# Squares into an idle buffer, fixed banks and another order of norm steps in a two-layer decoder step

## The chip, the cores and the metric

The kernel runs on the eight cores of one Trainium2 chip. Every core takes one prompt sequence of 2048 tokens and 16 of the 128 sample tokens, with a full copy of the weights, and no core waits for another. The metric is the time of the slowest core in microseconds, as the median of several executions. Five engines work side by side on a core, each through its own written program: TensorE (PE, matmuls), VectorE (DVE), ScalarE (ACT), GpSimd (POOL, which here also issues the weight transfers) and SyncE (SP, which issues the other transfers). They meet only at semaphores.

## The reference

Two layers run over the prompt's and the samples' rows, each with four sub-layers around a residual x of 1024 columns:

```
x += 1/2 * postnorm(SwiGLU(prenorm(x)))                    # FFN1, 2816 wide
h  = prenorm(x);  z = h @ W_in, split into three groups
     A: short gated convolution, B: gated mix of 128-row chunks,
     C: gated unit -> 31-tap convolution -> LayerNorm -> swish
x += postnorm(concat(y_A, y_B, y_C) @ W_out)
x += 1/2 * postnorm(SwiGLU(prenorm(x)))                    # FFN2
x += postnorm(sigmoid(prenorm(x) @ W_g) * (p[i] @ W_p))    # per-layer input
```

Every norm is a root-mean-square norm over a row's 1024 columns. So each sub-layer ends with a norm of its output, an addition to x, and the norm of the next sub-layer's input: two sums of squares, two reciprocal roots and three multiply-and-add passes for each block of 128 rows.

## The kernel before

**Tiles and passes.** A core's tokens are cut into two tiles of 1024 rows: the first in groups of 512, 256 plus the 16 samples, and 256 rows, the second in two groups of 512. x of a tile stays on the chip as eight blocks of 128 rows. Pass 1 is the first tile in layer 0, pass 2 the first tile in layer 1, passes 3 and 4 the second tile in the two layers. A pass is FFN1, the in-projections and convolutions, the out-projection, FFN2 and the per-layer input. Matmuls take 512 columns, in bfloat16, into PSUM, whose eight banks are handed out from a pool (`P.banks`).

**A written order.** `make_plan` builds one list of units, `P.order`. Each of the five programs walks that list and issues its own instructions of each unit, so the order of the list is the order on every engine, and an engine that waits holds all that is behind it. Banks, the SCR buffers (`P.scr`) and the HTOK buffers (`P.ht`) come from queues, each entry with the events on which it becomes free.

**The norm steps.** For a block with its output in a pair of banks: `r1` squares the output on ACT (L1229), with the row sum, and takes the reciprocal root in two small steps on POOL (L1175, L1177). `a1` multiplies by that and the gain on DVE (L1350) and adds to x: all on DVE (npool 0), half on DVE (L1354) and half on POOL (npool 1), or all on POOL (npool 2; L1182). `r2` squares the new x on ACT (L1233), with POOL steps L1186 and L1188. `h2` writes the normalised rows HTOK on DVE (L1357), `tp` turns them with eight TensorE transposes (L1651), and ACT copies them out (L1236). The samples' steps are called `q1`, `s1`, `q2`, `s2` and `tps`; `s1` and `s2` hold a POOL part and a DVE part (L1361, L1363) in one unit.

In r1 the squares, which nobody reads, go to an SCR buffer, in r2 to the HTOK buffer that h2 fills later.

**FFN.** Gate and up matmuls run in 22 slices with ACT's silu (L1261) and DVE's product (L1344). The down matmuls do six blocks one by one (`dn`, 44 matmuls each), then the last two together (`dn2`, L1542). Behind dn(i) stands tp(i-2), then r1, a1, r2, h2 of block i. After dn2 come the last two transposes, the samples' `tps`, and r1 of the two late blocks a and b; their other steps are handed as `side` into the next stage.

**Per-layer input.** For block i, `ple` runs 16 gate matmuls z and 4 matmuls p, ACT's tanh of z (L1321) and DVE's product with p (L1491), which leaves its result in p's banks; then r1, a1, r2, h2. The four banks of a block come in pairs from the pool. The old order per block is:

```
ple(i), side, tp(i-4), r1(i-1), r2(i-2), a1(i-1), h2(i-2)
```

In layer 1 there is no r2 or h2 to do: x is stored (SP, L1092), and in the first tile the first norms of the next tile (`first2`), whose x is staged in the hidden buffer, follow from block 4 on, with their transposes (`turn2`). The whole addition is POOL's (npool 2), but for the last block of the last layer.

**Convolutions.** `lnC(si)` is the LayerNorm of group C for the rows of one group, `cvC` its convolution, `cvA(si)` the product of the other groups (L1440), `inU` the projection with gelu. lnC takes matmuls on squares of the convolution. In the first tile lnC(2) and cvA(2) stand ahead of the inU groups of the later row groups.

**Start.** The program loads x, issues two weight loads, takes the first norms of four blocks with their transposes, and then issues the remaining loads of the seven weight slots.

## Time and profile before

| what | value |
| --- | --- |
| median of three runs | 2742.81 us (2741.15 to 3149.31) |
| profiled execution | 2757.54 us |
| its span, on core 6 | 2755.5 us |
| spans of cores 0 to 5 | 2734.4 to 2737.9 us |
| PE busy | 2565.6 us, 93% |
| DVE, ACT, POOL busy | 35%, 31%, 26% |
| granted TensorE clock on core 6 | 0.970 |

A profile shows one execution on the slowest core. "Busy" is the share of the span in which an engine ran an instruction; it says nothing of what a wait costs, as stages differ. A row of the timeline gives the start, the length, the engine, the line of the kernel, what is written and read, how many instructions are drawn together, and in brackets how long the engine was idle before and which instruction released it. A granted clock of 1.00 is 2.4 GHz; the other level is 1.2 GHz, and a window's figure is the mean over both.

### The profile page before, as it was taken

Reading aid. Unit: us, or ns where it says so; the run is one execution under the profiler, and the core shown is the slowest. Engines: PE = TensorE matmul, PEld = TensorE weight load, DVE = VectorE, ACT = ScalarE, POOL = GpSimd, SP = SyncE. Lnnn points to the kernel's source line nnn. Section 1 sums busy time; section 2 is a strip of 40 time slices with the busy share of each in tenths; the row PEclk is TensorE's granted clock in tenths of the full one; section 3 lists DMA queues with packets and bytes.
Section 4 is the critical chain, followed back from the end, with each engine's and each line's share of the span. In section 5 each row is a group of like instructions: output and inputs, shape, how many; then the busy total and the mean of one; then the engine's idle time right before and its main releaser. Section 6 shows DMA issues by size and latency. Waiting matters only on the chain.

```text
span 2755.5 us, 42004 instructions; the slowest of 8 cores (2734.4 to 2755.5 us)
## 1 busy us (share of the span) xinstructions
PE 2565.6 (93%) x15482; PEld 1363.6 (49%) x15708; DVE 969.3 (35%) x1532; ACT 862.9 (31%) x1487; POOL 730.0 (26%) x1197
## 2 busy tenths in 40 slices
PE   6999989999699997899969999989998999989997
PEld 3664545664367555466424444444443444434443
DVE  2223463223522345522342123641244123471134
ACT  3123453113422244411242124431134113451123
POOL 2221432002613123400151212430125221440014
PEclk9999977999899999999989999999999999999998
DMA  9661824441745264255186435544417451644502
GB/s 197 100 89 24 128 33 80 70 78 26 114 80 86 35 113 71 58 85 85 29 193 151 81 54 85 93 77 77 70 31 123 77 88 24 110 76 86 90 16 84
DMA packets 110391, 224.86 MB, mean 82 GB/s; under 512 B 8144, under 2 KB 14064, under 8 KB 110160
## 3 DMA queue, kind: packets, MB, share of 16 engines
q0 software_dynamic: 93392, 178.89, 41.5%
q1 hardware_dynamic: 16800, 43.28, 5.1%
q8 instruction: 129, 2.11, 0.3%
q14 instruction: 70, 0.57, 0.1%
HBM read 392.32 MB, written 9.70 MB: 146 GB/s over the span
## 4 chain that ended last, share of the span: by engine, by line
PE 77%; POOL 7%; DVE 6%; issue 5%; ACT 4%; DMA 0%; POOLq 0%; DVEq 0%; ACTq 0%; SPq 0%
PE PS L855 51%; PE PS L1531 16%; PE PS L1542 5%; POOL X L1182 3%; DVE SCR L1350 3%; PE PS L1596 2%; PE PS L1651 2%; POOL SS L1177 1%; ACT HTOK L1233 1%; POOL RING L1142 1%; ACT SCR L1229 1%; DVE PS L1483 1%; DVE HTOK L1357 1%; ACT H L1236 1%; PE PS L1567 0%
## 5 line engine op out<-in xcount | busy, mean ns | idle before, releaser
L855 PE MATMUL PS<-H,RING 128*128 128x512 bf16 (+2 forms) x8045 | 1457.5, 342 | 10.7 <-ACT H L1236 2.9
L855 PEld LDWEIGHTS PS<-H,RING 128*128 128x128 bf16 x8160 | 805.7, 99 | 643.9 <-issue 54.4
L1344 DVE TENSOR_TENSOR HIDR<-SCR,PS 128x512 bf16<-128x512 f32 (+2 forms) x440 | 257.0, 584 | 922.0 <-PE PS L855 915.3
L1261 ACT ACTIVATE SCR<-PS 128x512 f32<-128x512 f32 (+2 forms) x440 | 226.3, 514 | 927.1 <-PE PS L855 919.8
L1531 PE MATMUL PS<-RING,HIDR 128*128 128x512 bf16 x2065 | 456.1, 379 | 3.0 <-issue 0.6
L1142 POOL DMA_DIRECT2D RING<-W x176 | 136.4, 778 | 1108.6 <-PE PS L855 1051.0
L1531 PEld LDWEIGHTS PS<-RING,HIDR 128*128 128x128 bf16 x2112 | 205.7, 98 | 243.5 <-issue 0.8
L1357 DVE SCALAR_TENSOR_TENSOR HTOK<-X,SS,GN 128x1024 bf16<-128x1024 f32 x120 | 188.5, 1571 | 175.6 <-POOL SS L1188 159.0
L1233 ACT ACTIVATE HTOK<-X 128x1024 bf16<-128x1024 f32 x120 | 126.7, 1056 | 289.0 <-DVE X L1354 203.0
L1236 ACT ACTIVATE H<-PS 128x1024 bf16<-128x1024 bf16 x128 | 130.0, 1022 | 269.6 <-PE PS L1651 269.2
L855 PE MATMUL PS<-RING,H 128*128 128x512 bf16 (+1 forms) x758 | 184.1, 397 | 26.8 <-DVE SCR L1350 7.1
L1350 DVE SCALAR_TENSOR_TENSOR PS<-PS,SS,GP 128x1024 f32<-128x1024 f32 x56 | 72.4, 1293 | 306.4 <-POOL SS L1177 306.4
L1182 POOL TENSOR_TENSOR X<-X,SCR 128x512 f32<-128x512 f32 (+1 forms) x72 | 151.7, 2108 | 93.0 <-DVE SCR L1350 88.8
L1229 ACT ACTIVATE SCR<-PS 128x1024 bf16<-128x1024 f32 x128 | 130.4, 1021 | 138.9 <-PE PS L1531 107.2
L1651 PE MATMUL PS<-CST,HTOK 128*128 128x128 bf16 x1024 | 82.2, 228 | 91.2 <-DVE HTOK L1357 45.8
L1542 PE MATMUL PS<-RING,HIDR 128*128 128x512 bf16 x688 | 151.6, 379 | 0.9
L1175 POOL TENSOR_SCALAR SS<-SS 128x1 f32<-128x1 f32 x128 | 45.3, 354 | 366.3 <-ACT SCR L1229 363.4
L855 PEld LDWEIGHTS PS<-RING,H 128*128 128x128 bf16 (+1 forms) x784 | 77.0, 101 | 124.3 <-issue 47.0
L1651 PEld LDWEIGHTS PS<-CST,HTOK 128*128 128x128 bf16 x1024 | 68.4, 102 | 127.6 <-issue 112.4
L855 PE MATMUL PS<-RING,HIDR 128*128 128x512 bf16 x496 | 121.2, 401 | 5.0 <-ACT HIDR L1317 2.9
L1542 PEld LDWEIGHTS PS<-RING,HIDR 128*128 128x128 bf16 x704 | 68.8, 98 | 81.1
L1186 POOL TENSOR_SCALAR SS<-SS 128x1 f32<-128x1 f32 x128 | 34.2, 267 | 265.3 <-ACT HTOK L1233 261.3
(128 smaller groups left out, 1447.4 us busy)
## 6 DMA issues: line engine op xcount, KB each, us to landing
RING<-W POOLq DMA_DIRECT2D x156, 1024.0 KB, 10.4
X<-x SPq DMA_DIRECT2D x16, 512.0 KB, 12.1
GN<-GROW SPq DMA_DIRECT2D x16, 512.0 KB, 6.7
y<-X SPq DMA_DIRECT2D x16, 512.0 KB, 2.8
GP<-GROW SPq DMA_DIRECT2D x12, 512.0 KB, 9.3
RING<-W POOLq DMA_DIRECT2D x12, 512.0 KB, 7.7
RING<-W POOLq DMA_DIRECT2D x8, 768.0 KB, 9.5
HIDR<-x SPq DMA_DIRECT2D x2, 2048.0 KB, 12.2
```

The costliest lines, as they stand in the source:

```text
L855: ins = e.matmul(out, lhsT, rhs, start=i == 0, stop=i == len(terms) - 1)
L1142: e.dma_start(out=RING[u["slot"]][:, 0:size].rearrange("p (c f) -> p c f", f=1024), in_=Wd[c:c + size // 1024].rearrange("c p f -> p c f") ...
L1182: e.tensor_tensor(out=xh, in0=xh, in1=scr2(u["sc"])[:, a:1024], op=ALU.add).then_inc(S["pool"], 1)
L1229: e.activation(out=SCRP[u["sc"][0][0] // 2][:].bitcast(BF16)[:, 1024 * (u["sc"][0][0] % 2):1024 * (u["sc"][0][0] % 2) + 1024], in_=ps2(u[" ...
L1236: e.activation(out=Hv(t, si)[:, :, 128 * u["g"]:128 * u["g"] + 128], in_=psb(u["bk"], D).rearrange("p (k t) -> p k t", k=KC), func=AF.Copy ...
L1261: e.activation(out=scr(u["scr"], 0, n), in_=ps(u["bk"][0], 0, n), func=AF.Silu).then_inc(S["act"], 1)
L1344: e.tensor_tensor(out=HDs(t, si, u["j"]), in0=T, in1=ps(u["bk"][1], 0, n), op=ALU.mult).then_inc(S["dve"], 1)
L1350: e.scalar_tensor_tensor(out=t_, in0=y_, scalar=ss(q, 3), in1=GAIN[u["gp"]][:], op0=ALU.mult, op1=ALU.mult).then_inc(S["dve"], 1)
L1357: e.scalar_tensor_tensor(out=htok(u["sc"], 0, D), in0=xsrc(u), scalar=ss(u["q"], 7), in1=GN[:], op0=ALU.mult, op1=ALU.mult).then_inc(S["dv ...
L1531: ins = e.matmul(ps(u["bk"][i], 0, 512), HDs(t, si, k, g, g + 128), RING[u["ws"][k // 4][1]][:, o:o + 512], start=k == 0, stop=k == JC - 1)
L1542: ins = e.matmul(ps(u["bk"][2 * x + i], 0, 512), HDs(t, sx, k, 128 * g, 128 * g + 128), RING[u["ws"][k // 4][1]][:, o:o + 512], start=k == ...
L1651: ins = e.transpose(psb(u["bk"], D)[:, 128 * k:128 * k + 128], htok(u["sc"], 128 * k, 128 * k + 128), IDENT)
```

## The change

- Squares of r1 and r2 write to JUNK, columns 2 to 1025 of FAX, which holds convolution data only during the convolutions. The next Square waits for the last one's write. SCR is now taken in a1, HTOK in h2.
- In the per-layer input z always has banks 0 and 1, p alternates between 2, 3 and 4, 5, transposes use 6 and the samples 6 and 7. A helper `before(i)` puts h2 of block i-3 (or its store), r1(i-1), r2(i-2) and a1(i-1) ahead of ple(i). In layer 1 the addition is half on DVE for all blocks. The next tile's first norms and transposes begin earlier, and the transpose of its fourth block stands ahead of the last block's steps.
- In FFN's down stage the pairs alternate between banks 0, 1 and 2, 3, and the transposes come one block behind the norm, not two, at banks 4 and 5. The samples' steps come one block earlier. Behind dn2, r1 of a and b come first; the transposes of the last two single blocks are spread, one ahead of a1(a), the other in the next stage's second step.
- In the out-projection the transposes stand behind h2, and the samples' steps come two blocks earlier.
- The DVE parts of s1 and s2 are units of their own, s1x and s2x, placed later.
- lnC(2) and cvA(2) stand behind the first half of the later inU groups.
- At the start the first two weight loads come behind the norms of blocks 1 and 3.

The diff, cut to its core:

```diff
         P.nsite += 1
-        sc = pair(P.scr) if npool else [take(P.scr)]
-        u = P.new("r1", act=1, pool=2, bk=site["bk"], ready=site["ready"], q=q, half=half, eps=eps, npool=npool, sc=sc)
-        if not npool:
-            give(P.scr, sc[0], u.act(0))
-        site.update(q=q, npool=npool, sc=sc, rstd=u.pool(1), gbuf=P.gbuf)
+        u = P.new("r1", act=1, pool=2, bk=site["bk"], ready=site["ready"], q=q, half=half, eps=eps, junk=P.junk)
+        P.junk = u.act(0)
+        site.update(q=q, npool=npool, rstd=u.pool(1), gbuf=P.gbuf)
     def a1(site):
-        t, si, g, bk, npool, sc = (site[k] for k in ("t", "si", "g", "bk", "npool", "sc"))
+        t, si, g, bk, npool = (site[k] for k in ("t", "si", "g", "bk", "npool"))
+        sc = pair(P.scr) if npool else None
         u = P.new("a1", t=t, pool=min(npool, 1), dve=2 if npool < 2 else 1, xb=xblock(t, si, g), bk=bk, q=site["q"], npool=npool, sc=sc, rstd=site["rstd"],
                   gp=site["gbuf"], gev=("gp", 16 * P.ngp) if site["gbuf"] == "GP" else ("gq", 16 * P.ngq))
         x = ([u.dve(1)] if npool < 2 else []) + ([u.pool(0)] if npool else [])
...
     def r2(site):
-        sc = take(P.ht)
-        u = P.new("r2", act=1, pool=2, xb=xblock(site["t"], site["si"], site["g"]), q=site["q"], x=site["x"], sc=sc, staged=site.get("staged"))
-        site.update(xsq=u.act(0), xrstd=u.pool(1), ht=sc)
+        u = P.new("r2", act=1, pool=2, xb=xblock(site["t"], site["si"], site["g"]), q=site["q"], x=site["x"], staged=site.get("staged"), junk=P.junk)
+        P.junk = u.act(0)
+        site.update(xsq=u.act(0), xrstd=u.pool(1))
     def h2(site):
         t, si, g = site["t"], site["si"], site["g"]
         xb = xblock(t, si, g)
+        site["ht"] = take(P.ht)
         u = P.new("h2", dve=1, t=t, si=si, g=g, xb=xb, q=site["q"], x=site["x"] + [site["xsq"]], sc=site["ht"], rstd=site["xrstd"], ngn=P.ngn,
                   staged=site.get("staged"))
         site["h"] = u.dve(0)
         P.gnfree = P.gnfree + [u.dve(0)]
...
         def dn(si, g):
-            bk = pair(P.banks)
+            n = 2 * (len(sites) % 2)
+            bk = [bank(n), bank(n + 1)]
...
-            bk = pair(P.banks) + pair(P.banks)
+            bk = [bank(i) for i in (4, 5, 6, 7)]
...
         for i, (si, g) in enumerate(todo[:-2]):
-            if has_s and i == 4:
+            if has_s and i == 3:
                 ss = dn_s()
                 q1(ss, 0.5)
             sites.append(dn(si, g))
-            if i >= 2:
-                tp(sites[i - 2])
+            if has_s and i == 3:
+                s1(ss, EPS)
             if has_s and i == 4:
-                s1(ss, EPS)
                 q2(ss)
             if has_s and i == 5:
                 s2(ss)
             n1(sites[i], 0.5, EPS, 0)
+            if has_s and i == 3:
+                s1x(ss)
+            if 0 < i < len(todo) - 3:
+                tp(sites[i - 1], 4 + i % 2)
             n2(sites[i])
+            if has_s and i == 5:
+                s2x(ss)
         a, b = dn2(*todo[-2:])
-        tp(sites[-2])
-        tp(sites[-1])
+        out = {-1: [lambda: r1(a, 0.5, EPS, 1), lambda: r1(b, 0.5, EPS, 1), lambda: tp(sites[-2], 2), lambda: a1(a)],
+               0: [lambda: a1(b), lambda: r2(a), lambda: h2(a)], 1: [lambda: tp(sites[-1], at), lambda: r2(b), lambda: h2(b)], 2: [lambda: tp(a, at)], 3: [lambda: tp(b, at), more]}
         if has_s:
-            tps(ss)
-        return {-1: [lambda: r1(a, 0.5, EPS, 0), lambda: r1(b, 0.5, EPS, 1), lambda: a1(a)], 0: [lambda: a1(b), lambda: r2(a), lambda: h2(a)],
-                1: [lambda: r2(b), lambda: h2(b)], 2: [lambda: tp(a)], 3: [lambda: tp(b), more]}
+            out[1].append(lambda: tps(ss, at and 7))
+        return out
...
             P.new("xsload")
-            P.load_weights(2)
-
...
                 first(0, g)()
                 if g:
                     tp(begun[g - 1])
+                if g % 2:
+                    P.load_weights((g + 1) // 2)
...
             cvA(1)
-            if nsub > 2:
-                lnC(2)
-                cvA(2)
             for c in range(4):
                 for si in rest:
                     inU(si, c)
-            P.new("tail", act=3 if not last_tile else 0, t=t, l=l, has_s=has_s, last=last_tile, after=P.fcx, after2=P.fax[(nsub - 1, 1)])
+                if c == 1 and nsub > 2:
+                    lnC(2)
+                    cvA(2)
...
             nb = len(blocks(t, range(nsub)))
             for i, (si, g) in enumerate(blocks(t, range(nsub))):
-                if has_s and i == 6:
+                if has_s and i == 4:
                     ss = out_s()
                     q1(ss, 1.0)
                 so.append(outm(si, g))
                 if i == 0 and nsub > 2:
                     for hd in range(4):
                         spat(2, hd)
-                if has_s and i == 7:
-                    s1(ss, EPS)
-                if i >= 3:
-                    tp(so[i - 3])
                 r1(so[i], 1.0, EPS, 1)
                 if i:
                     r2(so[i - 1])
+                if has_s and i == 5:
+                    s1(ss, EPS)
                 a1(so[i])
+                if has_s and i == 6:
+                    s1x(ss)
                 if i:
                     h2(so[i - 1])
+                if i >= 3:
+                    tp(so[i - 3])
...
-                z, p = pair(P.banks), pair(P.banks)
+                n = len(sites)
+                z, p = [bank(0), bank(1)], [bank(2 + 2 * (n % 2)), bank(3 + 2 * (n % 2))]
...
+            def before(i):
+
+                if i >= 3:
+                    finish_one(sites[i - 3])
+                if 1 <= i <= n:
+                    r1(sites[i - 1], 1.0, 4.0 * EPS, 2 if nxt is not None else 1)
+                if 2 <= i <= n + 1:
+                    begin_one(sites[i - 2])
+                if 1 <= i <= n:
+                    a1(sites[i - 1])
+
...
+                before(i)
                 sites.append(ple(si, g))
...
                     gains(t, l, None, gnext)
                 if i >= 4:
                     turn_one(sites[i - 4])
-                if i >= 1:
-                    r1(sites[i - 1], 1.0, 4.0 * EPS, 2)
-                if i >= 2:
-                    begin_one(sites[i - 2])
-                if i >= 1:
-                    a1(sites[i - 1])
-                if i >= 2:
-                    finish_one(sites[i - 2])
...
+                if has_s and i == 7:
+                    s1x(ss)
                     if nxt is None:
                         P.new("sstore", x=ss["x"])
-                if nxt is None and not last_tile and i >= 4:
-                    if i >= 6:
-                        turn2(i - 6)()
-                    first2(i - 4)()
-            r1(sites[n - 1], 1.0, 4.0 * EPS, 2 if nxt is not None else 1)
-            begin_one(sites[n - 2])
-            a1(sites[n - 1])
-            finish_one(sites[n - 2])
+                if nxt is None and not last_tile:
+                    if i >= 5:
+                        turn2(i - 5)()
+                    for k in {4: [0, 1], 5: [2], 6: [3]}.get(i, ()):
+                        first2(k)()
+            if nxt is None and not last_tile:
+                turn2(3)()
+            before(n)
             if nxt is not None:
-                tp(sites[n - 4])
-                side = {0: [lambda: begin_one(sites[n - 1]), lambda: finish_one(sites[n - 1]), lambda: tp(sites[n - 3])], 1: [lambda: tp(sites[n - 2])],
-                        2: [], 3: [lambda: tp(sites[n - 1])]}
+                side = {0: [lambda: before(n + 1), lambda: tp(sites[n - 4])], 1: [lambda: before(n + 2), lambda: tp(sites[n - 3])], 2: [lambda: tp(sites[n - 2])],
...
             else:
-                finish_one(sites[n - 1])
+                before(n + 1)
+                before(n + 2)
...
                     side = {k - 4: [first2(k)] for k in range(4, 8)}
...
@@ -1225,12 +1256,11 @@
             if si is not None and t is not None:
                 c0, n, t0, npr, nsa = TILES[t][si]
             if kind == "r1":
-                w.wait_ge(*u["ready"], *[x for b in u["sc"] for x in b[1]])
-                e.activation(out=SCRP[u["sc"][0][0] // 2][:].bitcast(BF16)[:, 1024 * (u["sc"][0][0] % 2):1024 * (u["sc"][0][0] % 2) + 1024], in_=ps2(u["bk"]),
-                             func=AF.Square, scale=RD / u["half"], accum_out=ss(u["q"], 0)).then_inc(S["act"], 1)
+                w.wait_ge(*u["ready"], u["junk"])
+                e.activation(out=JUNK, in_=ps2(u["bk"]), func=AF.Square, scale=RD / u["half"], accum_out=ss(u["q"], 0)).then_inc(S["act"], 1)
             elif kind == "r2":
-                w.wait_ge(*u["x"], *u["sc"][1])
-                e.activation(out=htok(u["sc"], 0, D), in_=xsrc(u), func=AF.Square, scale=RD, accum_out=ss(u["q"], 4)).then_inc(S["act"], 1)
+                w.wait_ge(*u["x"], u["junk"])
+                e.activation(out=JUNK, in_=xsrc(u), func=AF.Square, scale=RD, accum_out=ss(u["q"], 4)).then_inc(S["act"], 1)
             elif kind == "tp":
```

## Rows read from the trace of the kernel before

**Rows 1.** The page's fourth part: the chain that ended last, its share by engine.
```profile
PE 77%; POOL 7%; DVE 6%; issue 5%; ACT 4%; DMA 0%; POOLq 0%; DVEq 0%; ACTq 0%; SPq 0%
```

**Rows 2.** TensorE's waits: engine, line, releaser: us in total, times, longest.
```profile
PE PS L1651 <- DVE HTOK L1357: 45.8, 23, 7.3
PE PS L855 <- DVE SCR L1350: 14.9, 11, 6.0
PE PS L855 <- DVE HIDR L1440: 14.2, 2, 7.2
```

**Rows 3.** Windows: length, busy (count) of PE, PEld, DVE, ACT, POOL, granted clock, DMA share, GB/s.
```profile
675.00:746.93 71.93, 51.20 (x308) 24.95 (x311) 33.73 (x31) 36.73 (x58) 45.81 (x53) 0.91 0.56 91
1372.60:1447.90 75.30, 46.69 (x265) 22.68 (x269) 33.41 (x30) 33.74 (x53) 41.59 (x50) 0.84 0.84 191
2041.90:2104.19 62.29, 49.06 (x261) 23.46 (x264) 36.52 (x28) 35.88 (x53) 42.63 (x51) 0.92 0.57 95
2696.30:2749.31 53.01, 38.90 (x189) 17.29 (x191) 25.60 (x22) 24.52 (x36) 28.49 (x32) 0.93 0.15 62
```

**Rows 4.** Timeline, layer 0, first tile (last row second): start, us, engine, line, what, count, idle.
```profile
720.88 3.27 POOL L1182 TENSOR_TENSOR X<-X,SCR 128x1024 f32<-128x1024 f32 x1 [0.51 <-DVE SCR L1350]
722.02 1.23 DVE L1491 SCALAR_TENSOR_TENSOR PS<-SCR,PS 128x1024 f32<-128x1024 f32 x1
723.37 1.02 ACT L1229 ACTIVATE SCR<-PS 128x1024 bf16<-128x1024 f32 x1
724.64 0.22 POOL L1175 TENSOR_SCALAR SS<-SS 128x1 f32<-128x1 f32 x1 [0.49 <-ACT SCR L1229]
725.68 1.28 DVE L1350 SCALAR_TENSOR_TENSOR SCR<-PS,SS,CB 128x1024 f32<-128x1024 f32 x1 [2.43 <-POOL SS L1177]
725.90 1.02 ACT L1321 ACTIVATE SCR<-PS 128x1024 f32<-128x1024 f32 x1 [0.39 <-PE PS L855]
727.11 1.02 PE L855 MATMUL PS<-RING,DP 128*128 128x512 bf16 x4 [1.31 <-DVE SCR L1350]
2080.26 3.43 DVE L1357 SCALAR_TENSOR_TENSOR HTOK<-X,SS,GN 128x1024 bf16<-128x1024 f32 x1
```

**Rows 5.** Timeline, last pass: two adds and the last half add.
```profile
2736.38 2.35 POOL L1182 TENSOR_TENSOR X<-X,SCR 128x1024 f32<-128x1024 f32 x1 [1.53 <-DVE SCR L1350]
2741.17 2.35 POOL L1182 TENSOR_TENSOR X<-X,SCR 128x1024 f32<-128x1024 f32 x1 [1.53 <-DVE SCR L1350]
2750.70 0.69 DVE L1354 TENSOR_TENSOR X<-X,SCR 128x512 f32<-128x512 f32 x1
```

**Rows 6.** Timeline, starts of the stage: first late r1, first gate matmul, first a1.
```profile
677.84 1.04 ACT L1229 ACTIVATE SCR<-PS 128x1024 bf16<-128x1024 f32 x1
678.15 1.02 PE L855 MATMUL PS<-RING,H 128*128 128x512 bf16 x4 [2.13 <-ACT H L1240]
2714.64 1.28 DVE L1350 SCALAR_TENSOR_TENSOR SCR<-PS,SS,CB 128x1024 f32<-128x1024 f32 x1 [0.60 <-POOL SS L1177]
```

**Rows 7.** Timeline, ends of the stage: transposes that TensorE waits for.
```profile
1445.25 1.01 PE L1651 MATMUL PS<-CST,HTOK 128*128 128x128 bf16 x8 [7.16 <-DVE HTOK L1357]
2109.18 0.61 PE L1651 MATMUL PS<-CST,HTOK 128*128 128x128 bf16 x8 [3.20 <-DVE HTOK L1357]
```

**Rows 8.** Timeline, TensorE after FFN1 in the last pass: the first late transpose.
```profile
2348.92 0.61 PE L1651 MATMUL PS<-CST,HTOK 128*128 128x128 bf16 x8 [0.86 <-DVE HTOK L1357]
```

**Rows 9.** Timeline, FFN1 down in the last pass: one block's r1 and h2.
```profile
2276.26 1.02 ACT L1229 ACTIVATE SCR<-PS 128x1024 bf16<-128x1024 f32 x1 [3.17 <-PE PS L1531]
2283.78 1.28 DVE L1357 SCALAR_TENSOR_TENSOR HTOK<-X,SS,GN 128x1024 bf16<-128x1024 f32 x1 [2.58 <-POOL SS L1188]
```

**Rows 10.** Timeline, out-projection of the second tile: two of POOL's adds.
```profile
1788.81 1.72 POOL L1182 TENSOR_TENSOR X<-X,SCR 128x512 f32<-128x512 f32 x1 [0.57 <-DVE SCR L1350]
1794.00 1.72 POOL L1182 TENSOR_TENSOR X<-X,SCR 128x512 f32<-128x512 f32 x1 [0.57 <-DVE SCR L1350]
```

**Rows 11.** Timeline, start of the program: the first up matmuls.
```profile
25.61 1.01 PE L855 MATMUL PS<-H,RING 128*128 128x512 bf16 x2 [1.26 <-ACT H L1236]
```

69 lines of the change are left out of this document (43 added, 26 removed).

## The prediction, made before the changed kernel ran

> **What bounds the kernel now.** I read the chain of work that ended last first. TensorE holds 77% of it, the small engines POOL, DVE and ACT together 17% [rows 1]. So nearly all of the time is matmul time, which the change leaves as it is, and the change can only win TensorE's waits. Next come TensorE's waits by releaser. The three lines shown are 74.9 us: 45.8 us of transposes held by the normalised row block (HTOK, L1357), 14.9 us of matmuls held by the weighted norm (L1350), and 14.2 us, in two pieces of up to 7.2, held by the convolution's DVE product L1440 [rows 2]. Third, where they lie: the windows run in each pass from the end of FFN2's last down matmuls to the point that releases the next stage (the last a1 in passes 1, 3 and 4, the next tile's first up matmul in pass 2). TensorE is busy 51.20 of 71.93 us, 46.69 of 75.30, 49.06 of 62.29 and 38.90 of 53.01, with a mean granted clock of 0.84 to 0.93 [rows 3]. The lost part of 1.0 is time at the lower of two levels, 1.2 instead of 2.4 GHz, after TensorE stood still, so a wait that goes also gives back clock. That is the per-layer input, and there the prediction is made.
>
> **Basis.** The sum is made on the profiled run, 2757.54 us: its span of 2755.5 and 2.0 around it. It stands 14.7 us above the median of 2742.81, and the gain is taken to be the same on both.
>
> **Layer 0's loop in the per-layer input (passes 1 and 3).** In the old order the matmuls of p(i) wait until a1(i−1) has read its bank: they start at 727.11, idle 1.31 before, and the previous add is at 720.88, so one block takes 6.2 us. The new order with p alternating between two fixed pairs breaks this wait. What is late next is a circle through POOL and DVE. The whole add on POOL takes 2.35 alone (2736.38). An h2 that starts with it at 2080.26 takes 3.43, so it ends 1.08 after the add; the row 720.88 shows the reverse, the add stretched to 3.27 behind an h2 [rows 4, 5]. Then r1's two POOL steps run to the a1 start (724.64 to 725.68, 1.04), a1 takes 1.28, and the next add follows. 2.35 + 1.08 + 1.04 + 1.28 = 5.75 us per block [rows 4]. The other new circle is a1(i−1) written ahead of the ple product: ple start to r1 is 1.35 (722.02 to 723.37), r1 to POOL 1.27 (to 724.64), to a1 1.04, a1 1.28: 4.9 us, shorter [rows 4]. TensorE alone needs 16 + 4 matmuls of 512 columns and 8 transposes, 4.27 + 0.45 = 4.7 us at 2.4 GHz. I take 5.75; the bounds are 4.8 and the old 6.2.
>
> **The stage's start.** Today r1(a) is issued at 677.84, 2.8 us after the down matmuls end, behind two transposed copies and the samples'; z(0) stands 2.13 us; the first block's a1 in the last pass is at 2714.64, 18.3 us after 2696.3 [rows 3, 6]. The change puts r1(a) first, defers a transpose and gives z its own banks: 18.3 − 2.8 − 2.1 − 0.7 (my estimate for r1's POOL steps, which today stand behind an h2 there) = 12.7 us. With 7 more blocks of 5.75 the last a1 stands at 53 us.
> - Pass 3: 62.3 → 53, 9.3 us; up matmuls that fill today's waits fall due behind it, of which I keep 1.6 (of the 3.20 us stop of transpose 2109.18 half remains filled) [rows 3, 7]. Gain **7.7** (0 to 16).
> - Pass 1: 71.9 → 53 + 1.6 for the samples' two pairs of POOL steps = 54.6, gain **17.3**. Weight issues on POOL stand in the same queue; if they again cut in, a few us less. Bounds 5 and 26.
> - Pass 2, layer 1: the half adds make the written DVE order longer, 1.35 + 1.27 + 1.04 + 1.39 (the last a1 at 2749.31 to the half add at 2750.70) + 0.61 (that add to the next product, as long as a half add, 0.69, bar its tail) = 5.66 per block [rows 3 to 5]. The next tile's first norms come two blocks earlier, so the 7.16 us stop of their transpose at 1445.25 goes [rows 7]. 12.7 + 7 × 5.66 = 52.3, then transpose, copy and the up, 56: 75.3 → 56, gain **19.3** (8 to 26).
> - Pass 4: today's blocks are already 4.79 apart (2736.38 to 2741.17) [rows 5], so the 5.6 us won at the start is eaten by 7 × (5.66 − 4.79) = 6.1. Gain **0** (−6 to +7).
> Together 44.3.
>
> **FFN down.** At the start of the in-projections the transpose of the first late block waits, 0.86 us at 2348.92; there are four such, 0.73 to 0.86, because r1 stands behind two copies [rows 8]. With r1 ahead they go: **3.2** (0 to 5). Transposes come one block after their norm instead of two: r1 at 2276.26, h2 at 2283.78 + 1.28, so 8.8 us of chain [rows 9], against 44 × 0.2133 = 9.4 us of matmuls per block. It fits by 0.6. Cover is the matmuls alone; samples' steps (s1, q2, s2) fall in blocks 3 to 5 of the first tile and can push it over. I take **−1** (−8 to 0).
>
> **Out-projection.** Adds come 5.19 us apart (1788.81, 1794.00) against 16 matmuls and 8 transposes, 3.9. The circle is add → r1 on POOL → a1 → add; the change moves the transposes behind h2 and the Squares into another buffer, neither of which is in it [rows 10]. **0** (−3 to +4).
>
> **Third group's LayerNorm.** Its matmuls wait up to 7.2 us in the first tile's two layers for the DVE product and the convolution's squares ahead [rows 2]. Four groups of inU (4 × 8 matmuls of 256 to 272 columns, 3.5 us at 2.4 GHz) now stand in that gap, for one more activation table load on ACT. Half of it is given back, as its product then feeds the out-projection later: **2.5 × 2 = 5** (0 to 8).
>
> **Squares, split samples' steps.** The Squares write to an idle buffer of the same size and type: same duration; they now wait for ACT's own last write only, hidden since ACT works in order. The split puts DVE's part behind other DVE work: no time where TensorE takes it up blocks later. **0**. On SP the stores of layer 1 come one block later; only the last one sets the end, behind the last a1 as now.
>
> **Start.** On POOL the first weight loads go behind the steps of the first norms; the first up matmul is at 25.61 [rows 11], when the transfers of x and weights are the limit. Fewer transfers beside x, but later weights: **−2** (−5 to +3).
>
> Sum: 44.3 + 3.2 − 1 + 0 + 5 + 0 − 2 = 49.5. 2757.54 − 49.5 = 2708.0 for a run like the profiled one, and less 14.7 as the median: **2693 us**.
>
> **One pair of banks for z.** z(i+1) now waits until the tanh has emptied z(i)'s pair. The tanh is 1.02 long (725.90) and starts some 0.2 after z, while p and a transpose, 0.85 + 0.45, run over it [rows 4]: just covered, and short by 0.4 where no transpose stands between. As TensorE needs only 4.7 of the 5.7 us of a block, I cost it at nothing; its cover is that idle time, and gone it costs 0.4 a block. The Trainium skill, "Perfetto Trace Analysis", section "Matmuls", says that independent groups should rotate through different PSUM banks, so that the evacuation of one overlaps the next group's matmuls. No row of before shows z on one pair. By that rule the sum would be the 2699 of the second rival below; by the rows it stays 2693.
>
> **Rivals.**
> - **TensorE-bound blocks.** If h2 and the add no longer meet, blocks fall to 4.8 us: 7 × 0.95 more in passes 1 and 3 and 7 × 0.86 in 2 and 4, 25 us more: 2668. For it: every piece of the circle starts from a wait that the change moves. Against: h2's 3.43 and the add's 3.27, both orders of the same meeting [rows 4]. Chance 0.20.
> - **z waits for its tanh.** If p and the transpose do not run over the tanh, its 1.2 us stand on top of TensorE's 4.7: 5.9 a block, 7 × 0.15 more in passes 1 and 3 and 7 × 0.24 in 2 and 4, 5.5 us: 2699, inside the forecast's own range. For it: one pair, and no other z to run. Against: p and the transpose are written behind z and wait for nothing of the tanh. Chance 0.08, counted in the forecast's.
> - **The new order has a longer circle.** If r2's steps (0.8 us) fall between the add and a1, a block takes 6.5 us, and the gain shrinks by 7 × 0.75 in passes 1 and 3 and 7 × 0.84 in 2 and 4: 22 us less: 2715. For it: 6.2 is today's, on engines no faster. Against: a1 waits only for r1's steps, which are written ahead of r2's. Chance 0.22.
> - **It does not do what it says**: the stops turn out to be weight issues and gain loads, not order. Then only the junction and LayerNorm count, 3.2 + 5: 2734. Chance 0.05.
> - **Slower.** The transpose one block after the norm in the down stages. There are 4 × 8 of them. If the chain is not 8.8 but over 11 us (a copy or the samples in between), TensorE waits 1.6 each, and all is lost; at 3.3 each it takes 105 − 50 = 55 us more than now, 2798. Each wait also comes with lower clock. For it: a slack of only 0.6. Against: nothing stands in ACT's, POOL's or DVE's queue there but the steps of one block, in the order of the chain. Chance 0.05.
>
> **Numbers.** Forecast 0.48 with its own range 2676 to 2708. The range takes it, most of the first two rivals, and leaves the last two out: 2664 to 2722. 2% is 54.9 us, to 2688, about what a measurement of this kernel can tell from no change. Faster by more than that: the first rival and 0.42 of the forecast's 0.48: 0.20 + 0.20 = 0.40; slower 0.05; same 0.55.
>
> **What would show it.** In the changed profile: adds in layer 0 about 5.75 apart, with h2 still 3.4 long beside them; the first a1 12.7 us after the down matmuls; no stop of z(0); p without waits on a1; the waits on L1357 down from 45.8 to under 20; transposes in the down stages without waits; the first tile's LayerNorm stop under 4; the first up near 25 to 28. Wrong would be: adds 4.8 or 6.5 apart, transposes of the down stages with over a microsecond each, or a mean clock in the windows no higher than now.

## The result, and the profile after

The changed kernel is faster: the ratio of its times to those of the kernel before, on the same chip, is 0.9853, with a 95% interval of 0.9824 to 0.9881. On the median shown before, 2742.81 us, that is 2702 us; the profiled execution took 2702.54 us. (The printed medians of the changed kernel's runs also hold disturbed executions, so ratios are compared, and where one die's cores ran slower the numbers are those of the other die's.) The forecast was 2693 with a range of 2664 to 2722: the direction and the range held, the gain is 1.5%, within the 2% that got the chance of 0.55, and 40 us came where 49.5 were forecast.

The page's fourth part of the changed kernel, the chain that ended last, answers to [rows 1]:

```profile
PE 79%; POOL 7%; DVE 6%; issue 4%; ACT 3%; DMA 1%; POOLq 0%; DVEq 0%; ACTq 0%; SPq 0%
```

TensorE's share went from 77% to 79%, so part of the waits is gone, not all. TensorE's waits (us in total, times, longest), against [rows 2]; the lines have moved by some 30: L1683 is the transpose, L1389 h2, L1382 a1, L1351 the tanh, L1472 the convolution's product:

```profile
PE PS L1683 <- DVE HTOK L1389: 37.8, 25, 5.4
PE PS L885 <- ACT SCR L1351: 23.6, 16, 3.2
PE PS L885 <- DVE SCR L1382: 14.6, 13, 2.9
PE PS L885 <- DMA RING<-W: 8.1, 1, 8.1
PE PS L885 <- DVE HIDR L1472: 3.9, 2, 1.9
```

The transposes' wait for h2 fell from 45.8 to 37.8 us and that for the convolution's product from 14.2 to 3.9. That is not all that the transposes won. In the kernel before they also waited under three other releasers, which [rows 2] leave out:

```profile
PE PS L1651 <- DVE SCR L1350: 15.4, 11, 3.9
PE PS L1651 <- ACT HTOK L1233: 13.3, 10, 2.4
PE PS L1651 <- DVE XS L1363: 7.6, 2, 4.0
```

These 36.3 us are gone; of transposes behind other releasers 1.5 us are left, besides the first one's wait for a constant. Two lines grew: matmuls wait 23.6 us for the tanh (0.8 before), and 8.1 us for the first weight. The wait for a1 is as long as before, 14.6, but event by event it lies elsewhere: 10.2 are now in the out-projections, 2.9 at the first up matmul behind pass 1, and 0.4 at one p of each pass. Of the transposes' 37.8 the per-layer inputs hold only 8.4, in pass 2, the start holds 8.3, and the out-projections 20.7.

The windows of the four stages, with the ends of [rows 3] (length, busy us and count of PE, PEld, DVE, ACT, POOL, granted clock, DMA share, GB/s):

```profile
658.20:716.98 58.78, 49.54 (x293) 23.93 (x291) 38.12 (x31) 38.07 (x60) 45.22 (x55) 0.91 0.52 88
1340.10:1398.12 58.02, 42.43 (x269) 20.87 (x266) 33.42 (x32) 32.47 (x51) 35.38 (x45) 0.96 0.81 199
1993.70:2052.41 58.71, 48.64 (x254) 22.49 (x252) 37.48 (x27) 36.91 (x55) 44.35 (x53) 0.91 0.50 82
2641.10:2694.46 53.36, 39.28 (x193) 17.35 (x190) 29.46 (x28) 24.54 (x36) 27.37 (x33) 0.94 0.17 70
```

71.93, 75.30, 62.29 and 53.01 us became 58.78, 58.02, 58.71 and 53.36. The granted clock rose from 0.84 to 0.96 in pass 2, where TensorE's busy time fell with it from 46.69 to 42.43 us, and hardly moved in the others.

To tell passes and other work apart, the span was cut at the ends of the last down matmuls (eight of them), and the median over the eight cores was taken for each stretch. The column of the forecast is its terms, with the sign turned:

| stretch, us | before | after | change | forecast |
| --- | --- | --- | --- | --- |
| start to end of FFN1 | 267.2 | 270.8 | +3.6 | +2 |
| pass 1, FFN1 to FFN2 | 390.2 | 385.9 | −4.3 | |
| pass 2, FFN1 to FFN2 | 389.2 | 386.8 | −2.4 | |
| pass 3, FFN1 to FFN2 | 360.7 | 361.7 | +1.0 | |
| pass 4, FFN1 to FFN2 | 361.5 | 359.7 | −1.8 | −7.2, the four together |
| pass 1, per-layer input to end of FFN1 | 307.2 | 294.8 | −12.4 | −17.3 |
| pass 2, the same | 308.0 | 293.7 | −14.3 | −19.3 |
| pass 3, the same | 292.0 | 284.3 | −7.7 | −7.7 |
| pass 4, per-layer input to the end | 59.0 | 59.9 | +0.9 | 0 |
| whole span | 2735.9 | 2696.6 | −39.2 | −49.5 |

(The medians of the stretches add up to −37.4.) The four stretches from FFN1 to FFN2 gave 7.5 together where 7.2 were forecast. What is short is in passes 1 and 2, 4.9 and 5.0 us, at the start, 1.6, and in the last pass, 0.9.

Behind pass 3's window, from its end to the end of FFN1, before and after (columns as in the windows):

```profile
2104.19:2334.93 230.74, 226.43 (x1064) 104.19 (x1083) 59.94 (x69) 49.03 (x81) 45.18 (x110) 0.99 0.41 70
2052.41:2279.16 226.75, 226.75 (x1096) 104.50 (x1094) 59.49 (x69) 48.10 (x78) 45.10 (x110) 1.00 0.44 76
```

The forecast circle itself can be read off. Timeline of core 0 in pass 1, from one add to the next, with the h2 and the r1 between:

```profile
679.10 2.35 POOL L1213 TENSOR_TENSOR X<-X,SCR 128x1024 f32<-128x1024 f32 x1 [0.51 <-DVE SCR L1382]
680.24 1.02 ACT L1260 ACTIVATE FAX<-PS 128x1024 bf16<-128x1024 f32 x1 [2.53 <-DVE PS L1523]
681.03 1.49 DVE L1389 SCALAR_TENSOR_TENSOR HTOK<-X,SS,GN 128x1024 bf16<-128x1024 f32 x1 [0.95 <-DMA GN<-GROW]
681.51 1.10 POOL L1206 TENSOR_SCALAR SS<-SS 128x1 f32<-128x1 f32 x1
682.75 0.57 POOL L1208 TENSOR_TENSOR SS<-SS,NHALF 128x1 f32<-128x1 f32 x1
683.50 1.28 DVE L1382 SCALAR_TENSOR_TENSOR SCR<-PS,SS,CB 128x1024 f32<-128x1024 f32 x1 [0.97 <-POOL SS L1208]
684.92 2.35 POOL L1213 TENSOR_TENSOR X<-X,SCR 128x1024 f32<-128x1024 f32 x1 [0.58 <-DVE SCR L1382]
```

The add runs 679.10 to 681.45, and h2 ends at 682.52, 1.07 later (1.08 forecast); r1's first POOL step takes 1.10 instead of 0.22 beside h2; then the root, a1 at 683.50, and the next add at 684.92. That is 5.82 us per block, where 5.75 was forecast from [rows 4]. In the last pass (two a1, with the half adds between them):

```profile
2671.73 1.28 DVE L1382 SCALAR_TENSOR_TENSOR SCR<-PS,SS,CB 128x1024 f32<-128x1024 f32 x1 [2.46 <-POOL SS L1208]
2673.12 0.69 DVE L1386 TENSOR_TENSOR X<-X,SCR 128x512 f32<-128x512 f32 x1
2673.16 1.78 POOL L1213 TENSOR_TENSOR X<-X,SCR 128x512 f32<-128x512 f32 x1 [1.53 <-DVE SCR L1382]
2677.41 1.28 DVE L1382 SCALAR_TENSOR_TENSOR SCR<-PS,SS,CB 128x1024 f32<-128x1024 f32 x1 [2.46 <-POOL SS L1208]
```

2671.73 to 2677.41 is 5.68 where 5.66 was forecast. The first a1 stands 12.6 us after the down matmuls in all four passes, forecast 12.7. What the forecast did not hold are blocks that are longer than the circle. Weight issues on POOL in pass 1:

```profile
687.22 3.09 POOL L1173 DMA_DIRECT2D RING<-W  x4
691.46 1.28 DVE L1382 SCALAR_TENSOR_TENSOR SCR<-PS,SS,CB 128x1024 f32<-128x1024 f32 x1 [3.10 <-POOL SS L1208]
```

The four issues stand between the add and r1's step, and from a1 to a1 it takes 7.96 us. At the end of pass 1 the samples' two POOL steps and then three more issues do the same, in gaps of 6.75 and 7.16 us:

```profile
706.82 1.19 POOL L1224 TENSOR_SCALAR SSS<-SSS 128x1 f32<-128x1 f32 x1
713.55 2.34 POOL L1173 DMA_DIRECT2D RING<-W  x3
```

In pass 2, ACT takes the samples' Square and then the Squares of the next tile's first norms:

```profile
1375.98 0.38 ACT L1276 ACTIVATE HTS<-PS 128x256 bf16<-128x256 f32 x1 [5.16 <-DVE PS L1527]
1380.45 1.01 PE L1683 MATMUL PS<-CST,HTOK 128*128 128x128 bf16 x8 [5.44 <-DVE HTOK L1389]
1382.69 1.28 DVE L1382 SCALAR_TENSOR_TENSOR SCR<-PS,SS,CB 128x1024 f32<-128x1024 f32 x1 [0.60 <-POOL SS L1208]
```

TensorE stands 5.44 us at their transpose, and that block takes 10.35 us. And at the start (the first line is of the kernel before):

```profile
2.35 1.52 POOL L1142 DMA_DIRECT2D RING<-W  x2
14.33 0.83 POOL L1173 DMA_DIRECT2D RING<-W  x1
31.19 2.29 PE L885 MATMUL PS<-H,RING 128*128 128x512 bf16 x5 [8.13 <-DMA RING<-W]
```

The first weight is issued at 14.33 instead of 2.35, and the first up matmul starts at 31.19 instead of 25.61 [rows 11].

### The profile page after: what moved, and what is told of

It reads as the page before. It is cut to its first block, busy times and chain, and to the rows that moved or that the text cites. A ratio compares the mean times of both kernels' runs of the same rounds, so it can differ in the third digit from the quotient of the medians.

```text
span 2701.0 us, 42574 instructions; the slowest of 8 cores (2693.6 to 2701.0 us)
## 1 busy us (share of the span) xinstructions
PE 2551.9 (94%) x15708; PEld 1351.8 (50%) x15708; DVE 977.0 (36%) x1546; ACT 865.4 (32%) x1489; POOL 734.5 (27%) x1205
## 4 chain that ended last, share of the span: by engine, by line
PE 79%; POOL 7%; DVE 6%; issue 4%; ACT 3%; DMA 1%; POOLq 0%; DVEq 0%; ACTq 0%; SPq 0%
PE PS L885 53%; PE PS L1563 17%; PE PS L1574 6%; POOL X L1213 3%; DVE SCR L1382 2%; PE PS L1628 2%; PE PS L1683 1%; POOL SS L1208 1%; POOL SS L1206 1%; DMA RING<-W 1%; DVE PS L1515 1%; ACT FAX L1260 1%; ACT L1250 1%; DVE HTOK L1389 0%; POOL RS L1235 0%
## 5 line engine op out<-in xcount | busy, mean ns | idle before, releaser
L885 PE MATMUL PS<-H,RING 128*128 128x512 bf16 (+2 forms) x8160 | 1442.7, 338 | 17.2 <-DMA RING<-W 8.1
L885 PEld LDWEIGHTS PS<-H,RING 128*128 128x128 bf16 x8160 | 796.4, 98 | 640.2 <-issue 28.6
L1563 PE MATMUL PS<-RING,HIDR 128*128 128x512 bf16 x2112 | 462.4, 379 | 0.8 <-DVE HIDR L1374 0.8
L1389 DVE SCALAR_TENSOR_TENSOR HTOK<-X,SS,GN 128x1024 bf16<-128x1024 f32 x120 | 193.5, 1612 | 175.5 <-POOL SS L1219 156.8
L1260 ACT ACTIVATE FAX<-PS 128x1024 bf16<-128x1024 f32 x128 | 131.1, 1024 | 369.4 <-PE PS L1563 195.0
L885 PE MATMUL PS<-RING,H 128*128 128x512 bf16 (+1 forms) x784 | 187.4, 395 | 26.1 <-ACT SCR L1351 23.6
L1263 ACT ACTIVATE FAX<-X 128x1024 bf16<-128x1024 f32 x120 | 126.8, 1057 | 260.9 <-DVE X L1386 164.5
L1574 PE MATMUL PS<-RING,HIDR 128*128 128x512 bf16 x704 | 153.2, 379 | 1.6 <-ACT SSS L1287 1.6
L1382 DVE SCALAR_TENSOR_TENSOR PS<-PS,SS,GP 128x1024 f32<-128x1024 f32 x48 | 62.1, 1293 | 234.6 <-POOL SS L1208 234.6
L1206 POOL TENSOR_SCALAR SS<-SS 128x1 f32<-128x1 f32 x128 | 52.4, 410 | 346.3 <-ACT FAX L1260 343.0
L885 PE MATMUL PS<-RING,HIDR 128*128 128x512 bf16 x512 | 123.3, 400 | 17.4 <-DVE SCR L1382 10.2
L1683 PE MATMUL PS<-CST,HTOK 128*128 128x128 bf16 x1024 | 80.0, 222 | 50.3 <-DVE HTOK L1389 37.8
L1683 PEld LDWEIGHTS PS<-CST,HTOK 128*128 128x128 bf16 x1024 | 67.3, 100 | 84.1 <-issue 64.1
L1217 POOL TENSOR_SCALAR SS<-SS 128x1 f32<-128x1 f32 x128 | 32.9, 257 | 260.7 <-ACT FAX L1263 255.3
```

The source lines that it names most:

```text
L885: ins = e.matmul(out, lhsT, rhs, start=i == 0, stop=i == len(terms) - 1)
L1260: e.activation(out=JUNK, in_=ps2(u["bk"]), func=AF.Square, scale=RD / u["half"], accum_out=ss(u["q"], 0)).then_inc(S["act"], 1)
L1263: e.activation(out=JUNK, in_=xsrc(u), func=AF.Square, scale=RD, accum_out=ss(u["q"], 4)).then_inc(S["act"], 1)
L1389: e.scalar_tensor_tensor(out=htok(u["sc"], 0, D), in0=xsrc(u), scalar=ss(u["q"], 7), in1=GN[:], op0=ALU.mult, op1=ALU.mult).then_inc(S["dv ...
L1563: ins = e.matmul(ps(u["bk"][i], 0, 512), HDs(t, si, k, g, g + 128), RING[u["ws"][k // 4][1]][:, o:o + 512], start=k == 0, stop=k == JC - 1)
L1574: ins = e.matmul(ps(u["bk"][2 * x + i], 0, 512), HDs(t, sx, k, 128 * g, 128 * g + 128), RING[u["ws"][k // 4][1]][:, o:o + 512], start=k == ...
```

## The experiments

Each kernel is the changed one with one edit, unless it says otherwise. The stretches are those of the table, from the median of the eight cores, or of the four cores of one die where that is said. Where nothing was edited, most of the per-layer inputs' stretches agree between kernels to 0.5 us, but those from FFN1 to FFN2 only to about 2.

**1. Weight loads at the start back in their place.**

```diff
             P.new("xsload")
+            P.load_weights(2)
             begun = []
```

> The changed kernel, but the first two weight loads are issued ahead of the first norms again, as before the change. The first stretch, to the end of the first FFN1, is 3.6 us longer in the changed kernel than before (270.8 against 267.2 us, medians of the eight cores). Theory A, the first weight arrives late (TensorE's 8.1 us wait for it at 31.19): the first stretch comes back to 267 to 268 us, the whole is 3 to 4 us shorter than the changed kernel. Rival B, the transfers are the limit either way and an earlier first weight only moves the waits to the second to fourth: within 1 us of the changed kernel.

The first stretch came to 267.0 us, −3.7; the span 2.1 shorter (the rest varies by 1 to 2 us). Timeline, POOL's first issue and the first up matmuls:

```profile
2.34 1.51 POOL L1174 DMA_DIRECT2D RING<-W  x2
26.66 8.79 PE L886 MATMUL PS<-H,RING 128*128 128x512 bf16 x32 [1.26 <-ACT H L1267]
```

The first up starts 4.5 us earlier than in the changed kernel. Theory A holds for the first stretch: this part of the change costs 3.7 us, and the first weight's arrival is its price.

**2. Weight issues spread.**

```diff
-        def more():
-            for slot, ev in freed:
+        def more(k):
+            def go():
+                slot, ev = freed[k]
                 P.free_slot(slot, [ev])
+            return go
...
- ... 3: [lambda: tp(b, at), more]}
+ ... 3: [lambda: tp(b, at), more(0)], 4: [more(1)], 5: [more(2)], 6: [more(3)]}
...
-                    for x in pw["g"] + [pw["p"]]:
-                        P.free_slot(x, [u.pe(1)])
+                    pw["ev"] = u.pe(1)
...
             before(n)
+            for x in pw["g"] + [pw["p"]]:
+                P.free_slot(x, [pw["ev"]])
```

(The last two pieces put the issues for the per-layer input's own weight slots behind the last block's steps.)

> The changed kernel, but the four weight issues that stand together in block 3 of the per-layer input (and at the same place behind FFN1) are spread over blocks 3 to 6, and the three of its last block come behind that block's norm. Theory A, the block time is a circle over POOL's add and a1, so what POOL issues between is added to it: the gaps between a1 of 7.9 to 8.4 us at the four issues shrink to about 6, each of passes 1 to 3 gets 2 to 4 us shorter, 6 to 12 in all. Theory B, the z banks' wait for the tanh sets the block time: the gaps at the issues stay over 7, the whole within 2 us of the changed kernel.

Pass 1 got 1.9 us shorter, pass 3 2.2, pass 2 0.2 longer; the span 1.8 shorter. POOL in pass 3, one issue between two adds:

```profile
2018.95 2.36 POOL L1216 TENSOR_TENSOR X<-X,SCR 128x1024 f32<-128x1024 f32 x1 [0.58 <-DVE SCR L1385]
2021.25 0.85 POOL L1176 DMA_DIRECT2D RING<-W  x1
2025.14 2.36 POOL L1216 TENSOR_TENSOR X<-X,SCR 128x1024 f32<-128x1024 f32 x1 [0.93 <-DVE SCR L1385]
```

A gap with four issues was 8.3 us in pass 3; with one it is 6.19 here, and 5.84 in the three blocks behind. So the issues do cost time in the two passes of layer 0, but 4.1 us where 6 to 12 were expected. The expectation counted pass 2: there the gap with four issues falls from 7.34 to 5.69 and the last a1 comes 1.3 us earlier, and the stretch is no shorter, so something other than these blocks sets its end; the first norms are the likely cause, which this run does not show.

**3. Tanh ahead of the second Square.** The step ple is cut into its matmuls, ACT's tanh and DVE's product, so that the three can be written apart.

```diff
-            def before(i):
+            def before(i, mid=lambda: None):
...
                     r1(sites[i - 1], 1.0, 4.0 * EPS, 2 if nxt is not None else 1)
+                mid()
                 if 2 <= i <= n + 1:
...
-                before(i)
-                sites.append(ple(si, g))
+                site, tanh, prod = ple(si, g)
+                before(i, tanh)
+                prod()
+                sites.append(site)
```

> The changed kernel, but ACT takes the tanh of block i ahead of the Square r2 of block i-2 (which waits for the add), not behind it; all other engines keep their order. Theory A, the circle over POOL and DVE sets the block time and z's wait for the tanh (23.6 us, 16 times) is slack in it: the waits on the tanh fall below 8 us, other waits of TensorE take their place, the adds stay 5.8 us apart in layer 0 and 5.7 in the last pass, the whole within 3 us of the changed kernel. Theory B, the single pair of z banks sets the block time: the 23.6 us go, the whole is 10 to 20 us shorter.

The waits on the tanh stayed at 25.0 us, and the span was 3.5 longer. This settles nothing: tanh(i) still stood behind r1(i−1), which waits for DVE's product, so z's banks were freed no earlier. The edit had to be made again:

**4. Tanh ahead of both Squares.** As 3, with the call moved up:

```diff
             def before(i, mid=lambda: None):
 
+                mid()
                 if i >= 3:
...
-                mid()
                 if 2 <= i <= n + 1:
```

> The changed kernel, but ACT takes the tanh of block i ahead of both Squares, r1 of block i-1 (which waits for DVE's product) and r2 of block i-2; so z's banks are emptied as soon as z is done, and z(i+1) no longer waits for anything that the norm chain holds. Other engines keep their order. In the run before with the tanh between r1 and r2 the waits on it stayed at 25.0 us. Theory A, a circle over POOL and DVE sets the block time and z's wait was slack in it: waits on the tanh below 8 us, the a1 of layer 0 stay 5.8 us apart and those of the last pass 5.7, the whole within 4 us of the changed kernel's 2696.6 (median of the cores' spans). Theory B, the z pair sets the block time: blocks fall under 5.3, the whole is 10 to 20 us shorter.

The waits on the tanh fell from 23.6 us to 1.6, below the 8 of theory A. The same waiting now stands at p, for a1 (TensorE's waits, columns as above; a1 is L1394 here):

```profile
PE PS L897 <- DVE SCR L1394: 34.5, 28, 3.0
```

Two successive a1 in pass 3:

```profile
2037.46 1.28 DVE L1394 SCALAR_TENSOR_TENSOR SCR<-PS,SS,CB 128x1024 f32<-128x1024 f32 x1 [0.90 <-POOL SS L1220]
2043.24 1.28 DVE L1394 SCALAR_TENSOR_TENSOR SCR<-PS,SS,CB 128x1024 f32<-128x1024 f32 x1 [0.90 <-POOL SS L1220]
```

5.78 us, and 5.75 in the last pass (5.68 before the edit). So the 23.6 us at z were slack in the regular blocks, as theory A says, and taking that wait away won nothing. The span is 6.0 longer, though, and theory A allowed 4: 0.6, 2.1, 0.0 and 0.8 are in passes 1 to 4, and the rest is not in the edited stretches.

**5. The old order, the banks kept.**

```diff
+            def oldorder(i):
+                if 1 <= i <= n:
+                    r1(sites[i - 1], 1.0, 4.0 * EPS, 2 if nxt is not None else 1)
+                if 2 <= i <= n + 1:
+                    begin_one(sites[i - 2])
+                if 1 <= i <= n:
+                    a1(sites[i - 1])
+                if 2 <= i <= n + 1:
+                    finish_one(sites[i - 2])
...
-                before(i)
                 sites.append(ple(si, g))
...
                     turn_one(sites[i - 4])
+                oldorder(i)
...
-            before(n)
+            oldorder(n)
```

(The calls behind the last block are put back in the same way.)

> The changed kernel with its fixed banks, but inside the per-layer input the norm steps stand behind the block's matmuls again as before the change (product of block i ahead of a1 of block i-1, h2 of block i-2 behind it). Theory A: the banks broke the old 6.2 us circle, and the order adds nothing in layer 0, so passes 1 and 3 stay within 4 us of the changed kernel; in the last pass the written order no longer holds a1 ahead of the product, blocks fall from 5.7 to about 4.8 us, 5 to 6 us shorter. Theory B, the order of the steps is what won: passes 1 and 3 lose over 5 us each, the last pass does not get shorter.

Pass 1 lost 6.6 us and pass 3 7.9, which is all that pass 3 had gained; pass 2 lost 1.4 and the last pass gained 0.9. The span is 16.6 longer. Theory B holds in layer 0, and the reason that stood under the forecast's loop falls; in the last pass the 0.9 is far from theory A's 5 to 6. In pass 2 the order is worth only 1.4 of the 14.3 us: with the old order and the fixed banks, TensorE's longest stop at a transpose in pass 2 is 3.9, for 7.16 before [rows 7]. The first a1 comes 15.5 to 15.8 us after the down matmuls instead of 12.6, and the regular blocks of layer 0 are 6.29 apart (others 5.7, or 7.4 to 9.4). One round of the circle in pass 3:

```profile
2051.86 1.02 PE L894 MATMUL PS<-RING,DP 128*128 128x512 bf16 x4 [1.37 <-DVE SCR L1391]
2052.72 0.61 PE L1692 MATMUL PS<-CST,HTOK 128*128 128x128 bf16 x8
2053.43 1.02 ACT L1275 ACTIVATE H<-PS 128x1024 bf16<-128x1024 bf16 x1 [1.82 <-PE PS L1692]
2054.35 1.02 ACT L1269 ACTIVATE FAX<-PS 128x1024 bf16<-128x1024 f32 x1
2056.73 1.28 DVE L1391 SCALAR_TENSOR_TENSOR SCR<-PS,SS,CB 128x1024 f32<-128x1024 f32 x1 [2.50 <-POOL SS L1217]
2058.16 1.02 PE L894 MATMUL PS<-RING,DP 128*128 128x512 bf16 x4 [1.37 <-DVE SCR L1391]
```

p is followed by the transpose, the transpose by ACT's copy, the copy by r1, POOL's steps and a1, and a1 by the next p. In the old order r1 stands behind the copy on ACT, and the copy waits for a transpose that TensorE takes behind p. The two pairs for p give only one block of room, which a late r1 uses up. The reverse, the new order with banks from the pool, was not run, so what the order is worth without these pairs stays open; so does r1's place alone, as the other norm steps moved with it.

**6. The whole add on POOL in layer 1.**

```diff
- ... 2 if nxt is not None else 1)
+ ... 2 if nxt is not None or i < n else 1)
```

> The changed kernel, but in layer 1 the addition is POOL's alone again for all blocks but the last, as before the change (passes 2 and 4). Theory A, in the last pass DVE's written order is the circle (product to r1 to a1 to half add to product, 5.68 us): without the half add it falls to 4.8 to 5.1, the last stretch from 59.9 to 54 to 56 us. Theory B, z's wait for the tanh is the circle: the last stretch stays within 1 us. Pass 2 (293.7): the whole add takes POOL 0.6 us longer beside the next tile's first norms; within 3 us either way by A.

The last stretch fell from 59.9 to 55.8, and its adds are 4.95 apart (2667.42 and 2672.37). Pass 2 stayed (294.0 against 293.7). So the change's half add is a loss of 4.1 us in the last pass, and the circle through DVE's written order is its cause.

**7. The LayerNorm back in its place.**

```diff
             cvA(1)
+            if nsub > 2:
+                lnC(2)
+                cvA(2)
             for c in range(4):
```

> The changed kernel, but lnC(2) and cvA(2) stand ahead of the later inU groups again. Theory A, the four inU groups now fill the LayerNorm's stop: the stretches from FFN1 to FFN2 of the first tile (385.9 and 386.8) get 2 to 4 us longer each. Theory B, what they won comes from the late blocks' transposes and the samples' steps: under 1 us each. The other stretches stay.

Pass 1 from FFN1 to FFN2 got 2.5 us longer, pass 2 0.4, the span 3.0. TensorE's wait for the convolution's product is back:

```profile
PE PS L885 <- DVE HIDR L1472: 15.1, 2, 8.1
```

15.1 us against 3.9: the move takes 11 us out of that wait and wins 3 at most. Much is given back in the same stretch: matmuls wait 7.7 us, six times, for gelu's output in the changed kernel, and 3.5 us, twice, here; and at the inU groups and the mix behind them the changed kernel has small waits that add up to 1.7 us in each of the first tile's two layers. By the numbers it is A for pass 1 and B for pass 2, but the 2.5 are little over what these stretches vary by. The per-layer inputs of passes 1 and 2, which the edit does not touch, are 1.7 and 0.9 shorter here; why was not followed.

**8. The down stage as before.**

```diff
-            if 0 < i < len(todo) - 3:
-                tp(sites[i - 1], 4 + i % 2)
+            if i >= 2:
+                tp(sites[i - 2], 4 + i % 2)
...
-        out = {-1: [lambda: r1(a, 0.5, EPS, 1), lambda: r1(b, 0.5, EPS, 1), lambda: tp(sites[-2], 2), lambda: a1(a)],
-               0: [lambda: a1(b), lambda: r2(a), lambda: h2(a)], 1: [lambda: tp(sites[-1], at), lambda: r2(b), lambda: h2(b)], 2: [lambda: tp(a, at)], 3: [lambda: tp(b, at), more]}
+        out = {-1: [lambda: tp(sites[-2], 2), lambda: tp(sites[-1], 3), lambda: r1(a, 0.5, EPS, 1), lambda: r1(b, 0.5, EPS, 1), lambda: a1(a)],
+               0: [lambda: a1(b), lambda: r2(a), lambda: h2(a)], 1: [lambda: r2(b), lambda: h2(b)], 2: [lambda: tp(a, at)], 3: [lambda: tp(b, at), more]}
```

> The changed kernel, but the down stages' transposes come two blocks behind their norm again, and behind the last down matmuls both late transposes stand ahead of r1 of the two late blocks, as before. Theory A, r1's place sets the start of the stage that follows: a1 of the first block in the per-layer input comes at 14.5 to 15.5 us instead of 12.6, passes 1 to 4 get 1.5 to 3 us longer each, the four stretches from FFN1 to FFN2 0.7 to 1 us each; 9 to 15 in all. Theory B, the circle of the blocks behind it absorbs the start: under 4 in all.

On cores 4 to 7 the span is 40.1 longer, 11.5 and 10.2 of it in the first tile's stretches from FFN1 to FFN2. That is neither theory: with the fixed banks, the old lag makes matmuls of the last down pair wait for the copy of a transpose (15.3 us, eight times), and transposes wait behind the samples' steps (12.4 us, twice). It says that the new lag and the fixed banks belong together, not what the lag costs by itself. The stages behind start with the first a1 at 14.1, and passes 1 to 4 lose 2.6, 4.2, 3.2 and 1.3. To keep these apart:

**9. Only r1 late.** The second part of the edit above alone.

> The changed kernel, but behind the last down matmuls both late transposes stand ahead of r1 of the two late blocks, as before the change; the transposes inside the down stage keep the new lag, which the run with both undone did not keep apart. Theory A: the first block's a1 in the per-layer input comes 1.5 us later (14.1, as in that run), passes 1 to 4 get 1.3 to 4 us longer each, the stretches from FFN1 to FFN2 0 to 1 us each, 6 to 12 in all. Theory B, the blocks behind absorb it: under 4 in all.

On cores 4 to 7: first a1 at 14.1 instead of 12.6, passes 1 to 4 longer by 0.5, 1.2, 1.4 and 1.5, the four stretches from FFN1 to FFN2 by 3.3 together, the span by 9.3. That is theory A taken as a whole, with less in passes 1 and 2 than it expected: the place of r1, ahead of both late transposes, is worth 4.6 us in the per-layer inputs. The 3.3 elsewhere are nearly all in one stretch, pass 1's from FFN1 to FFN2 (3.4), and not far above what these stretches vary by.

**10. The samples' Square one block later.**

```diff
                     ss = ple_s()
+                if has_s and i == 5:
                     q1(ss, 1.0)
```

> The changed kernel, but in the per-layer input the samples' Square q1 stands one block later, behind the first two of the next tile's first norms in pass 2. In the changed kernel the block with it takes 10.35 us in pass 2, and TensorE stands 5.4 us at the first norms' transpose; ACT is idle 5.2 us ahead of q1, which waits for DVE's product of the samples. Theory A, q1's place is the 5 us that pass 2 lacks: that block falls to about 8, pass 2 gets 2 to 4 us shorter. Theory B, the first norms' own Squares, POOL steps and h2 in the circle are: the block stays over 9.5, pass 2 within 1 us.

The block of 10.35 us fell to 8.33, and pass 2 got 2.2 shorter; the other per-layer inputs stayed. So 2 of the 5 us that pass 2 lacks are q1's place. In the remaining 2.6 us of that block over the circle, the rows show two h2 and two pairs of POOL steps of the first norms between r1's Square and a1; no run takes them out.

**11. The half add behind the product.** The step a1 is cut into a1d (DVE's weighted norm and POOL's half of the add) and a1x (DVE's half). Both layers then have half adds.

```diff
                 if 1 <= i <= n:
-                    a1(sites[i - 1])
+                    a1d(sites[i - 1])
...
                 sites.append(ple(si, g))
+                if i:
+                    a1x(sites[i - 1])
...
             before(n)
+            a1x(sites[n - 1])
```

> The changed kernel, but in the per-layer input a1 is cut in two: DVE takes the weighted norm of block i-1, then the product of block i, and only then its half of the addition of block i-1 (half and half with POOL in both layers). Theory A, the circle from the product over r1 and a1 back to the next product holds the half add only because it is written between them, and in layer 0 h2 meets a whole add on POOL: in the last pass blocks fall from 5.68 to 4.9 to 5.1, the last stretch from 59.9 to 54 to 56 us; in layer 0 from 5.83 to 5.2 to 5.6, passes 1 and 3 2 to 4 us shorter. Theory B, the blocks are held by TensorE's single z pair or by POOL alone: last stretch within 1 us, layer 0 within 1 us.

The span is 14.7 us shorter: passes 1 to 3 by 4.1, 2.7 and 3.8, the last stretch by 5.3 (54.6). DVE and POOL in the last pass:

```profile
2669.69 1.28 DVE L1412 SCALAR_TENSOR_TENSOR SCR<-PS,SS,CB 128x1024 f32<-128x1024 f32 x1 [1.64 <-POOL SS L1230]
2670.89 1.22 DVE L1552 SCALAR_TENSOR_TENSOR PS<-SCR,PS 128x1024 f32<-128x1024 f32 x1
2671.12 1.27 POOL L1235 TENSOR_TENSOR X<-X,SCR 128x512 f32<-128x512 f32 x1 [1.53 <-DVE SCR L1412]
2672.02 0.92 DVE L1415 TENSOR_TENSOR X<-X,SCR 128x512 f32<-128x512 f32 x1
2674.58 1.28 DVE L1412 SCALAR_TENSOR_TENSOR SCR<-PS,SS,CB 128x1024 f32<-128x1024 f32 x1 [1.64 <-POOL SS L1230]
```

2669.69 to 2674.58 is 4.89; in pass 3 the blocks came to 5.35. Both are as theory A had them (4.9 to 5.1, 5.2 to 5.6). The 4.89 is also the circle that the prediction put second, at 4.9: product, r1, a1 and the next product. In layer 1, where nothing but the order of one instruction on DVE differs, this shows that DVE's written order, not TensorE or its banks, was the bound; in layer 0 the half adds came with it.

**12. Four edits together** (1, 2, 10 and 11).

> The changed kernel with four edits together: first two weight loads ahead of the first norms, weight issues of the down stages and of the per-layer input spread, the half add behind the product, the samples' Square one block later. Theory A, they lie on different stretches and add up: 3.7 + 4 + 14 to 16 + 2 = 24 to 26 us below the changed kernel's 2696.6 (median of spans), 2671 to 2675, a ratio to the kernel before of 0.974 to 0.978. Theory B, with the circles gone TensorE's own matmuls bound the blocks and the spread issues and the half add win the same time: 15 to 20 us, 2677 to 2682. At the blocks: a1 in layer 0 about 5.2 apart, also at the weight issues, below 6.

The ratio to the kernel before is 0.9778, with an interval of 0.9722 to 0.9834; the median of the cores' spans is 2674.8, 21.8 below the changed kernel. DVE and POOL in pass 3:

```profile
2019.42 1.28 DVE L1417 SCALAR_TENSOR_TENSOR SCR<-PS,SS,CB 128x1024 f32<-128x1024 f32 x1 [0.91 <-POOL SS L1235]
2022.06 0.85 POOL L1200 DMA_DIRECT2D RING<-W  x1
2024.77 1.28 DVE L1417 SCALAR_TENSOR_TENSOR SCR<-PS,SS,CB 128x1024 f32<-128x1024 f32 x1 [0.91 <-POOL SS L1235]
```

5.35 from a1 to a1 at a weight issue too. The start is worth 2.7 here, passes 1 to 3 4.5, 5.3 and 5.3, the last pass 5.3. The whole lies between the two expectations; in pass 1 the spread issues and the half add won 4.5 together, not the 6.0 that they won apart, so there they share some of the same time. This kernel is faster than both.

## Why the prediction was right or wrong

- **The step that failed.** "With 7 more blocks of 5.75 the last a1 stands at 53 us", and the same for pass 2 with 5.66: the sum took all seven blocks of a pass as regular ones. The regular blocks came as forecast; the odd ones were put at nothing, or named and not put into the sum. From the first a1 to the last it is 46.2 us in pass 1 and 46.1 in pass 3, for 40.25, and 50.3 in pass 2, for 39.6.
- **Where it is.** Right: the gain is in the per-layer inputs of passes 1 to 3 and none in the last. The stretches from FFN1 to FFN2 give 7.5 for 7.2, but this sum is met in part by luck: the LayerNorm's term in it was too large.
- **The circle of 5.75.** Right in size, 5.82, and in its parts, h2 ending 1.07 after the add and r1's step held beside it. Wrong in the wait that it took as the old circle, p for a1. The two pairs alone do not break it: with the pairs and the old order the blocks stayed at 6.29 (experiment 5). The wait of p was the last link of a longer circle, over the transpose and ACT's copy to r1, which the new order opens; by the rows it is r1 ahead of the copy that does it, which no edit shows by itself. The block was also misnamed: DVE takes a1(i−1) behind the product that needs p(i), so p(i) can only wait for a1(i−2). And 6.2 was no general price: before, two of pass 1's seven gaps had it, and four of pass 3's were 5.4 to 5.8.
- **The start of the stage.** Right in size, 12.6 for 12.7, but not by its parts: r1's place, forecast at 2.8, is worth 1.5 us together with the late transposes (experiment 9). So another part is larger than forecast, which was not followed, and the sum is in part luck.
- **Pass 1, 17.3.** Mis-sized by 4.9. The term had 41.85 us from the first a1 to the last (40.25, and 1.6 for the samples' POOL steps); they take 46.2. Weight issues on POOL lengthen one gap to 7.96 and the last to 7.16 (5.84 and 5.77 with the issues spread, experiment 2); "a few us less" was named and not put into the sum. The samples' steps make the 6.75, which the 1.6 covers. The first gap, 6.86, was not foreseen: POOL takes r2's steps of the late block, from 674.67 on, ahead of r1's at 675.59.
- **Pass 2, 19.3.** Mis-sized by 5.0. The first norms of the next tile, moved two blocks earlier, were counted at nothing. The stop of 7.16 us at their transposes, which was to go, came back as 5.44 and 2.99. The first norms stand in the circle: their block takes 10.35 against 5.68, of which 2.0 are the samples' Square that is written ahead of them (experiment 10). The first up came 2 us later than forecast (58.0 for 56) and did not wait for the last a1, as the sum had it: that one stands at 62.9, so the rest of the per-layer input runs beside the next tile's up matmuls. The other 3 us are lost there. On the profiled cores the time from the first up to the end of FFN1 went from 233.4 to 234.8 us, with a new wait of 1.46 us at a transpose (1411.39); the rest was not followed. Of the 14.3 us won, the order explains 1.4 and r1's place 1.2; the banks and the earlier first norms were not undone one by one.
- **Pass 3, 7.7.** The sum met it, by luck and not by its steps. The window gave 3.6 us (62.29 to 58.71) where 9.3 were forecast. All of it is the start, the first a1 at 12.6 for 17.0: the blocks behind it took 45.3 us before and 46.1 now, so the circle won nothing there. 4 more came behind the window, where a loss of 1.6 was put: TensorE was idle for 4.3 us there, 3.20 of them at the transpose of 2109.18 [rows 7], and now for none. The forecast kept half of that stop.
- **Pass 4, 0.** Right, +0.9, and by its step: 5.68 a block against 4.79.
- **LayerNorm, 5.** Too large: 3 at most (experiment 7), as part of the wait moves on to gelu's output.
- **FFN down, +3.2 and −1.** The first is not shown apart: without r1's place, 3.3 us are lost outside the per-layer inputs, in stretches that vary by about 2 (experiment 9). For the second, the first tile's down stages hold six waits of 0.4 to 0.8, 2.9 us together (0.6 before), and the second tile's none, so the chain of 8.8 fitted, at a loss near 2.
- **Out-projection and Squares, 0.** No run undoes them one by one. In the out-projections transposes still wait 20.7 us for h2.
- **Start, −2.** Too small: 3.6 us lost, by the late first weight (experiment 1).
- **What was to show it.** The adds 5.8 apart, the first a1, no stop of z(0), p with at most 0.4 of wait for a1, and the LayerNorm's wait (at most 1.9) came. The h2 beside the adds takes 1.5 to 2.5 us in these blocks, not 3.4. The transposes' wait for h2 did not fall below 20: what is left of it lies mostly in the out-projections, which the 45.8 held as well and the forecast of 20 forgot. The first up, at 31.19, is later than the 25 to 28 named. The clock rose in pass 2 and a little in pass 4; in passes 1 and 3 it is 0.91 for 0.91 and 0.92, a sign that the prediction named for being wrong.
- **The rivals.** The bank rival came true as a wait and not as time: z does wait for its tanh, 23.6 us in all, and taking that away won nothing (experiment 4). The Trainium skill, "Perfetto Trace Analysis", section "Matmuls", asks for rotating banks; here the trace agrees that one pair makes the matmuls wait, and the blocks stay 5.8 apart without that wait. TensorE-bound blocks did not come. The longer circle, r2's steps between the add and a1, came in the first gap of passes 1 and 3, 6.86, and in no regular block. The slower rival did not come.
- **2% as what can be told from no change.** Too coarse: the interval, 0.9824 to 0.9881, tells 1.5% from none.

## What to carry to other kernels

A wait on the busiest engine names the last link of a circle, not the circle: follow the written order of every in-order engine from that wait back to itself before saying which edit opens it, and expect no gain from an edit that only moves the wait within it. When a block's time is such a circle, an instruction that one of its engines takes between two links is paid for, in whole or in part (here the half add of 0.69 us by 0.8 a block, four weight issues of 3.09 by 2.1), so cost the odd blocks one by one and not as so many times the regular one. An addition that two engines share should be written behind whatever the next link waits for.

## What the runs showed that was not expected

POOL's half add takes 1.78 us beside DVE's half of the same add (2673.16 above), and 1.27 where DVE reads PSUM in that time (2671.12 in experiment 11); DVE's half then takes 0.92 instead of 0.69. So the two halves, started together, do not run side by side for their whole length.
